# Eight places for expert tiles instead of six, with the gate tiles of the next pair loaded a pair ahead

### What does this kernel compute?

```python
for g in range(G):
    hg = jax.nn.silu(jnp.einsum('td,edf->tef', t, w_gate[g])) * jnp.einsum('td,edf->tef', t, w_up[g])
    y = y + jnp.einsum('tef,efd->td', hg * combine[:, g, :, None], w_down[g])
```

### Which lines change?

There are two more places, slots 6 and 7: one over memory that the split activations of other stages use, one in the arena. Gate tiles of pairs with even numbers stay in slots 0 and 3; those of odd pairs go to slots 6 and 7. The gate tiles of pair 1 are loaded right after the six tiles of pair 0. From then on, in step p (1 to 6), the queue issues the gate tiles of pair p+1 (not in step 6), then up and down of pair p. From pair 7 on, where the number of pairs is known only at run time, a pair's tiles are loaded in the old order, with the gates always in slots 6 and 7. The loop of TensorE holds two pairs now, run three times, then pair 6, then the loop over the rest; the queue's first loop is unrolled. Some arena areas move to make room.

```diff
--- before.py
+++ after.py
@@ -546,6 +546,8 @@
+    with nc.sbuf_tensor("ahead_a", [P, TILE], F32) as ahead_a:
+        pass
     xh = sb("x_high", [P, KC, T0], F32R)
...
@@ -564,7 +566,8 @@
-    RANK_AT = 7424
+    RANK_AT = 6768
+    AHEAD_AT = RANK_AT + 144
...
@@ -575,15 +578,20 @@
     arena = sb("arena", [P, ARENA])
+    ahead_b = arena[:, AHEAD_AT:AHEAD_AT + TILE]
...
+    def expert_slot(s):
+
+        return {6: ahead_a[:, :], 7: ahead_b}[s] if s >= SLOTS else ring[:, s, :]
+
     def slot(s, k=8):

-        return ring[:, s, :].rearrange("p (k n) -> p k n", k=k)
+        return expert_slot(s).rearrange("p (k n) -> p k n", k=k)
...
@@ -684,7 +692,7 @@
-    raw2 = area(8 * REAL, 8, REAL, at=pos[0])
+    raw2 = area(8 * REAL, 8, REAL, at=0)
...
@@ -778,7 +786,7 @@
-    moe_w = [[sem(f"moe{l}_w{s}") for s in range(SLOTS)] for l in range(2)]
+    moe_w = [[sem(f"moe{l}_w{s}") for s in range(SLOTS + 2)] for l in range(2)]
...
@@ -880,6 +888,10 @@
                                  A["w_dense"][bass.ds(i * 4 + (first + j), 1), :, :].rearrange("a p n -> p (a n)")
                                  ).then_inc(w_full[mlp_slots[name][j]], 16)
 
+        def gate_slots(p):
+
+            return (6, 7) if p % 2 else (0, 3)
+
         def load_experts(l):
             held = uses["moe", l, "tiles"]
 
@@ -887,35 +899,39 @@
 
                 sp.wait_ge(*(tile_free(held[s]) if s < DENSE_SLOTS else (psum_full, read[segment_end[l] - 1])))
 
-            def load_pair(wait, row):
-
-                for w in range(3):
-                    for x in range(2):
-                        s = 3 * x + w
-                        wait(s)
-                        sp.dma_start(ring[:, s, :],
-                                     A["w_expert"][l, bass.ds(row(x) + w, 1), :, :].rearrange("a p n -> p (a n)")
-                                     ).then_inc(moe_w[l][s], 16)
-
+            def load_tile(s, row):
+
+                sp.dma_start(expert_slot(s), A["w_expert"][l, row, :, :]).then_inc(moe_w[l][s], 16)
 
             for w in range(3):
                 for x in range(2):
                     take_slot(3 * x + w)
-                    sp.dma_start(ring[:, 3 * x + w, :], A["w_expert"][l, 3 * x + w, :, :]).then_inc(
-                        moe_w[l][3 * x + w], 16)
-
-            def taken(p):
-                return lambda s: sp.wait_ge(moe[l]["pe"], p * 6 + pe_read[s % 3])
-
-            with sp.Fori(1, EXPERTS // 2 - 1) as p:
-                load_pair(taken(p), lambda x: p * 6 + 3 * x)
+                    load_tile(3 * x + w, 3 * x + w)
+            for x in range(2):
+                take_slot(6 + x)
+                load_tile(6 + x, 6 + 3 * x)
+            for p in range(1, EXPERTS // 2 - 1):
+                if p < EXPERTS // 2 - 2:
+                    sp.wait_ge(moe[l]["pe"], p * 6 + pe_read[0])
+                    for x in range(2):
+                        load_tile(gate_slots(p + 1)[x], 6 * (p + 1) + 3 * x)
+                for w in (1, 2):
+                    sp.wait_ge(moe[l]["pe"], p * 6 + pe_read[w])
+                    for x in range(2):
+                        load_tile(3 * x + w, 6 * p + 3 * x + w)
             sp.wait_ge(route_ready, l + 1)
             sp.wait_ge(item_ready, l + 1)
             pairs = sp.value_load(pairs_i[0:1, 0:1], min_val=EXPERTS // 2, max_val=PAIRS)
             with sp.Fori(EXPERTS // 2 - 1, pairs) as p:
                 e = [sp.value_load(expert_i[0:1, bass.ds(p * 2 + (x - EXPERTS + 2), 1)], min_val=0, max_val=EXPERTS - 1)
                      for x in range(2)]
-                load_pair(taken(p), lambda x: e[x] * 3)
+                for w in range(3):
+                    sp.wait_ge(moe[l]["pe"], p * 6 + pe_read[w])
+                    for x in range(2):
+                        s = 6 + x if w == 0 else 3 * x + w
+                        sp.dma_start(expert_slot(s),
+                                     A["w_expert"][l, bass.ds(e[x] * 3 + w, 1), :, :].rearrange("a p n -> p (a n)")
+                                     ).then_inc(moe_w[l][s], 16)
             return pairs
 
 
@@ -1501,14 +1517,20 @@
                 pe.matmul(psum[:, 4 + b, :], yeh[:, 0:P], yeh[:, 0:512], start=True, stop=True).then_inc(M["pe"], 1)
             pe.wait_ge(route_ready, l + 1)
             pairs = pe.value_load(pairs_i[0:1, 0:1], min_val=EXPERTS // 2, max_val=PAIRS)
-            with pe.Fori(0, pairs) as p:
+
+            def pair(p, gates, gate_loads):
+
                 pe.wait_ge(M["xe_act"], p + 1)
                 pe.wait_ge(M["xe_dve"], p + 1)
+                for s in gates:
+                    pe.wait_ge(moe_w[l][s], gate_loads)
                 for g in range(2):
-                    for x in range(2):
-                        pe.wait_ge(moe_w[l][3 * x + g], p * 16 + 16)
+                    if g == 1:
+                        for x in range(2):
+                            pe.wait_ge(moe_w[l][3 * x + 1], p * 16 + 16)
+                    w = [slot(s) for s in (gates if g == 0 else (1, 4))]
                     for k in range(KC):
-                        mm = both([slot(g), slot(3 + g)], g, xe, k, slice(0, 512), k == 0, k == KC - 1)
+                        mm = both(w, g, xe, k, slice(0, 512), k == 0, k == KC - 1)
                     mm.then_inc(M["pe"], 1)
                 pe.wait_ge(M["y_low"], p + 1)
                 pe.wait_ge(M["oht"], p + 1)
@@ -1527,6 +1549,13 @@
                         mm = both([slot(2, 4), slot(5, 4)], 2 + half, hmid, f, slice(512 * half, 512 * half + 512),
                                   f == 0, f == 3)
                 mm.then_inc(M["pe"], 1)
+
+            with pe.Fori(0, EXPERTS // 4 - 1) as i:
+                pair(i * 2, (0, 3), i * 16 + 16)
+                pair(i * 2 + 1, (6, 7), i * 16 + 16)
+            pair(EXPERTS // 2 - 2, (0, 3), EXPERTS // 4 * 16)
+            with pe.Fori(EXPERTS // 2 - 1, pairs) as p:
+                pair(p, (6, 7), p * 16 - 48)
             pe.wait_ge(M["y_low"], pairs + 1)
             pe.wait_ge(M["oht"], pairs + 1)
             scatter(True)
```

More of the change, by code:

```diff
@@ L716, in program @@
     npf = area(1)
-    assert pos[0] <= RANK_AT and 5376 + 8 * REAL <= RANK_AT, pos[0]
+    assert pos[0] <= RANK_AT and AHEAD_AT + TILE <= EXPERT_AT, pos[0]
     expert_i = sb("expert_i", [1, 2 + OVER], I32)
```

### What did one profiled run look like?

The page is one execution under the profiler, slowest core; times in us unless marked ns, Lnnn a source line. Parts: engine busy times, 40 slices in busy tenths (PEclk is TensorE's granted clock), DMA queues, the critical chain, the costliest instruction groups (busy, mean ns, idle before and its releaser), DMA issues.

```text
span 1644.9 us, 25202 instructions
## 1 busy us (share of the span) xinstructions
PE 1513.6 (92%) x9959; PEld 1162.7 (71%) x9959; DVE 830.1 (50%) x1305; ACT 596.1 (36%) x1048; POOL 192.0 (12%) x191
## 2 busy tenths in 40 slices
PE   7997899999789999889999899899898989999997
PEld 6775899999469999888989754444657864444544
DVE  6877576667767666685567411111555542111213
ACT  4555454444555444534544211111423521111111
POOL 1000332222514322300000000000200000000000
PEclk9997999999999999989999799999999989999998
DMA  9041354555124445435511699999724159999993
GB/s 390 2 154 51 142 205 154 198 193 205 52 98 159 178 181 204 154 113 195 198 59 52 256 387 429 428 429 428 296 103 154 52 232 424 429 429 429 428 428 136
DMA packets 28752, 379.72 MB, mean 231 GB/s; under 512 B 3446, under 2 KB 4854, under 8 KB 5888
## 3 DMA queue, kind: packets, MB, share of 16 engines
q1 hardware_dynamic: 27312, 373.99, 56.9%
q0 software_dynamic: 928, 4.30, 0.7%
q10 hardware_dynamic: 432, 0.32, 0.1%
HBM read 377.51 MB, written 1.09 MB: 230 GB/s over the span
## 4 chain that ended last, share of the span: by engine, by line
PE 65%; DMA 16%; DVE 11%; ACT 3%; POOL 2%; issue 2%; SPq 0%; DVEq 0%; POOLq 0%; ACTq 0%
DMA ring<-w_expert_dram 15%; PE psum L1478 13%; PE psum L1049 12%; PE psum L1051 12%; PE psum L1050 12%; PE psum L1471 2%; PE psum L1071 2%; DVE weight_low L2054 2%; POOL xn L996 1%; PE psum L1460 1%; PE psum L1371 1%; PE psum L1369 1%; PE psum L1370 1%; PE psum L1262 1%; ACT x_high L1656 1%
## 5 line engine op out<-in xcount | busy, mean ns | idle before, releaser
L1049 PE MATMUL psum<-x_high,weight_low 128*128 128x256 f32 (+1 forms) x1304 | 384.5, 295 | 34.3 <-DVE weight_low L2054 13.5
L1051 PE MATMUL psum<-x_high,weight_high 128*128 128x256 f32 (+1 forms) x1304 | 376.2, 289 | 0.0
L1050 PE MATMUL psum<-x_low,weight_high 128*128 128x256 f32 (+1 forms) x1304 | 376.0, 288 | 0.0
L2054 DVE TENSOR_TENSOR weight_low<-ring,weight_high 128x1024 fp32r<-128x1024 f32 x195 | 254.6, 1318 | 129.8 <-ACT weight_high L1625 129.3
L1049 PEld LDWEIGHTS psum<-x_high,weight_low 128*128 128x128 f32 x1304 | 251.7, 193 | 49.3 <-issue 21.0
L1478 PE MATMUL psum<-ring,xn 128*64 128x512 f32 x1152 | 259.8, 606 | 21.7 <-DMA ring<-w_expert_dram 21.5
L1625 ACT ACTIVATE weight_high<-ring 128x1024 fp32r<-128x1024 f32 x195 | 204.2, 1054 | 156.6 <-PE psum L1051 133.4
L1051 PEld LDWEIGHTS psum<-x_high,weight_high 128*128 128x128 f32 x1304 | 252.4, 194 | 0.0
L1050 PEld LDWEIGHTS psum<-x_low,weight_high 128*128 128x128 f32 x1304 | 251.3, 193 | 1.6 <-issue 1.2
L1478 PEld LDWEIGHTS psum<-ring,xn 128*64 128x64 f32 x1152 | 90.5, 140 | 187.4 <-issue 187.4
L1050 PE MATMUL psum<-hidden_low,weight_high 128*128 128x272 f32 (+1 forms) x512 | 145.8, 285 | 0.0
(11 more groups left out here) (323 smaller groups left out, 2061.0 us busy)
## 6 DMA issues: line engine op xcount, KB each, us to landing
ring<-w_expert_dram SPq DMA_DIRECT2D x108, 2048.0 KB, 16.3
ring<-w_dense_dram SPq DMA_DIRECT2D x68, 2048.0 KB, 8.2
arena<-scratch_dram POOLq DMA_DIRECT2D x1, 3328.0 KB, 23.3
constants_sb<-constants_dram SPq DMA_DIRECT2D x1, 1559.5 KB, 11.9
hT<-x_dram SPq DMA_DIRECT2D x1, 1088.0 KB, 5.1
out_dram<-xn SPq DMA_DIRECT2D x8, 128.0 KB, 1.8
constants_sb<-constants_dram SPq DMA_DIRECT2D x1, 848.0 KB, 15.2
arena<-scratch_dram POOLq DMA_DIRECT2D x1, 832.0 KB, 13.8
```

The lines of the kernel that those rows point to most:

```text
L1049: pe.matmul(o, wl[:, c % 4, cols], high, start=start, stop=False)
L1050: pe.matmul(o, wh[:, c % 4, cols], low, start=False, stop=False)
L1051: return pe.matmul(o, wh[:, c % 4, cols], high, start=False, stop=stop)
L2054: v.tensor_tensor(split_view(wl, (name, j), c), quarter_view((name, j), q), split_view(wh, (name, j), c).bitcast(F32), ALU.subtract).then_ ...
```

### What were the times without the change?

| what | value |
|---|---|
| median of three runs | 1642.81 us |
| the profiled execution: its time / its span | 1646.81 us / 1644.9 us |
| PE busy | 1513.6 us (92%) |
| DMA, whole span | 379.72 MB, mean 231 GB/s |
| loads of expert tiles | 108 of 2048 KB, median 16.3 us from issue to landing |
| the chain that ended last: share of DMA of expert tiles | 15% |
| first gate product of the first / second expert layer | 940.48 us / 1340.61 us after the start |
| granted TensorE clock, mean | 0.961 |

### What did the forecast say?

The prediction took the DMA to bound the later pairs of the expert layers. Savings of 3.3 to 5.0 us in the first layer and about 6 in the second, together about 10, gave 1633 us, 8 times in 10 between 1628 and 1639.

### Faster or slower?

New time over old: 0.9956, so close to no change.

The changed kernel takes 1637.12 us (median of ten runs, 1631.54 to 1639.89); the kernel before took 1642.91 us in the ten runs beside it. The ratio is 0.9956 with an interval of 0.9945 to 0.9967, so the change saves 7.2 us (5.4 to 9.0) by the ratio and 5.8 us by the two medians.

What follows compares the result with a forecast made beforehand.

Steps and rivals of the forecast that it cites:

- The main cause: Expert layers: two gate tiles of pair 1 move into idle DMA time, a head start of at most 9.8 us a layer.
- Waits at pairs 3 to 5 stay: Expert layers: up loads up to pair 5 keep the same tiles ahead; only from step 6 do up tiles land earlier.
- What is given back: Step 6: the down load finds its slot still being read, giving back some 3 to 4 us of the head start.
- First layer: 3.3 to 5.0 us: First expert layer, up of pairs 5 to 7: 58.7 us becomes 53.8, saving 5.0, or 3.3 if the slower product stays.
- Second layer: about 6 us: Second expert layer: four pairs after pair 5, worth at most 9.8 us, less 3 to 4 given back: about 6.
- The end follows both layers directly: Whole kernel: savings of both layers, together about 10 us, reach the end, as the last up tile sets the last products.
- The other side: Expert layers: four code copies make TensorE wait for instructions, 1 us a pair or more, near 1651 us; slower: chance 0.05.

### Why the prediction held, and where its size was off

The forecast was 1633 us (1628 to 1639), 10 us saved; 1637.1 us were measured, 5.8 us saved by the medians and 7.2 by the ratio. The time lies inside the range and the mechanism is the one that was forecast, but the saving was put too high.

**The main cause.** TensorE needs 26.88 us for a pair and the six tile loads take 29.36 us, so in the kernel before the later pairs of each layer wait for weights, always at the up product. The change loads two tiles of each layer, the gates of its second pair, in time in which the DMA stood still (0 and 2 GB/s in the 7 us from the first gate product of the two layers). That head start lets two pairs of each layer run without a wait: two times the difference, 2.48 us, is 5.0 us a layer, and the layers came out 5.0 and 4.9 us shorter in one trace of the changed kernel, 5.1 and 4.4 in a second. With the gate tiles still loaded a pair ahead but none of them in the idle time the kernel took 1653.0 us, 8.7 us by the ratio more than before: this order of loads is a loss without the head start. With the places and the code but every load at its old moment it took 1647.0 us, not measurably different from before (ratio 0.9997 to 1.0029).

**Waits at pairs 3 to 5 stay.** This step (pairs are counted from 0) said that the head start is spent on gate tiles until the queue comes to the pair at which it loads no gates ahead, pair 6. In both layers of the changed kernel's first trace the waits of pairs 3 to 5 stayed and those of pairs 6 and 7 went. With the loads reordered so that pair 4 is the one at which no gates are loaded ahead, pairs 4 and 5 ran free and 6 and 7 waited, and the kernel took 1636.1 us.

**What is given back.** The forecast put 3 to 4 us on pair 6's down loads, which find their places still being read, and nothing on its up loads. For the down loads that was right: in the second layer their gap costs 3.4 us (282 GB/s instead of 428 for 10 us). But the up loads find their places still being read too, and their gap costs another 1.3 us (351 GB/s for 7 us). Both were issued within 0.05 us of the end of the product that reads the place. Of a head start of 9.8 us about half is left, two pairs' worth.

**First layer: 3.3 to 5.0 us.** The lower figure was for the case that the up product after pair 5's wait stays slow (8.78 us instead of 7.09, as before the change). It measured 5.0 and 5.1. In the first trace that product did stay slow, but the one of pair 7 (8.73 us before) went with its wait, so the upper figure came. That was luck: the forecast had not counted on the second of these. In the second trace pair 5's product was not slow.

**Second layer: about 6 us.** It measured 4.9 and 4.4: pairs 8 and 9 wait 2.3 us each again, a full wait each, since the gap at the up loads had been put at nothing: 9.8 less 3.4 and 1.3 us is 5.1 us, just two pairs' worth. This term was 1.1 to 1.6 us too large; these are lengths of single traces, and one slow product in a layer can be worth 1.7 us, so the size of the miss is rough.

**"The end follows both layers directly."** With this the forecast added the two layers up to the whole, and this is the step that failed in part. The layers bring 9.5 to 9.9 us in the two traces, the whole kernel 7.2 us by the ratio. The stretch between the layers is 1.0 to 1.5 us longer in all three traces of kernels with loads in the idle time. In the trace of the changed kernel the matmuls of the last scatter take 0.41 us each from the fifth on, where all but the first took 0.28 before, and the first dense product after the layer comes 0.8 us later, counted from the last down product. But the two kernels without such loads show a delay of 1.0 and 1.1 us at the same place and make most of it up before the second layer, so the cause of the longer stretch stays open. The rest, about 1 to 1.5 us, lies inside the intervals and isn't located. A small cost of the longer code is not ruled out. Nor is it that the layers bring less in a usual execution: both traces of the changed kernel (1631.5 and 1633.7 us) lie below their medians (1637.1 and 1638.8 us), while in the one with the reordered loads (1641.4 us, median 1636.1) the layers bring only 6.0 us.

**The other side**, TensorE waiting for instructions in the four copies of the pair's code, at 1651 us: down products without a weight wait between them start 26.87 us apart in the new code and did in the old, and no wait of TensorE in the layers for its own instructions is longer than 0.4 us. That price was not paid.

### What carries over to other kernels?

In this transfer-bound loop extra buffers saved nothing by themselves (ratio 1.0013 with every load at its old moment); they paid for the tiles that they let the queue load while it would stand still, at most those tiles' transfer time (9.8 us a layer, of which about 5 came out). Then follow the order of the loads: the head start reaches the engine only when the tile that it waits for moves forward, and part of it is lost at every load that then finds its place still being read. Measure such a change from the first to the last product of its own stretch as well as by the whole time: the 930 us ahead of the first layer differed by 7 us between two traces, as much as the gain.

### What did the runs show of the hardware?

One core kept 428 to 429 GB/s from HBM to SBUF through the later pairs of both layers. The Trainium skill, "DMA: Bandwidth & Descriptors", section "Where 436 GB/s comes from", puts the ceiling of the SBUF ports at 435 GB/s, and the trace agrees. It also says that about 358 GB/s, half of what a stack of HBM gives, binds such loads; this kernel runs on one core, and there the measurement decides: 429.

An up product of 32 matmuls took 7.09 us after a wait of 2.28 us, and the same product of the next pair 8.78 us after one of 2.27 us. In the second the granted clock is 0.80 of full speed, so part of it ran at 1.2 instead of 2.4 GHz; just before, in the wait, it was still 1.00:

```profile
1059.45:1066.50 7.05, 7.05 (x33) 2.65 (x33) 0.00 (x0) 0.00 (x0) 0.00 (x0) 1.00 1.00 428
1086.60:1088.80 2.20, 0.00 (x0) 0.02 (x1) 0.00 (x0) 0.59 (x1) 0.00 (x0) 1.00 0.98 417
1088.81:1097.50 8.69, 8.69 (x32) 3.13 (x32) 0.00 (x0) 0.00 (x0) 0.00 (x0) 0.80 1.01 432
```

These are stretches of the kernel before. While the DMA is the bound, a slow product costs nothing: pair 6 waited 0.59 us after it instead of 2.3, and its up product came 29.37 us after pair 5's as ever. At pair 5 of the changed kernel the same fall (8.78 us) costs its 1.7 us, as no wait follows that could take it up. Where such falls land differs from run to run; 27 runs of the kernel before on one chip lay between 1638.31 and 1649.96 us, over 11 us apart, more than the change is worth. The mean granted clock goes with the time: 0.967 in the shortest of them, 0.960 in the longest.
